# The first expert's down weights asked for after the first row gather has landed

### What does this kernel compute?

```python
hid = jax.nn.silu(jnp.einsum('nd,edf->nef', xt, w_gate)) * jnp.einsum('nd,edf->nef', xt, w_up)
hid = hid * combine.astype(hid.dtype)[..., None]      # zero but for the two chosen experts
y = jnp.einsum('nef,efd->nd', hid, w_down)            # 16 experts, d = 1024, f = 256
```

### Which lines change?

Down of expert 0 leaves its place between the h rows of tile 7 and the gate and up weights of expert 1. It is asked for in the pass of the 8 sample tokens (t is NT), between the writes of their x rows and of their h rows, after a wait of SP for the first row gather (`xg_in0` at 16).

```diff
                         sp.wait_ge(s["res_done"], TILES + t + 1)
                         sp.dma_start(drows(d_x2, t), xb[j % 2][0:rows[t], :]).then_inc(x_out[j % 2], 16)
+                        if t == NT:
+                            sp.wait_ge(s["xg_in0"], 16)
+                            load_expert(sp, 0, (2,))
                         sp.wait_ge(s["h_done"], j + 1)
                         sp.dma_start(drows(d_h3, t), hb[j % 2][0:rows[t], :]).then_inc(h_out[j % 2], 16)
                         if t == NT - 1:
-                            load_expert(sp, 0, (2,))
                             load_expert(sp, 1, (0, 1))
```

### What does the profiler show before the change?

One profiled execution on the slowest core, in us unless ns is written; L12 is line 12 of the kernel. 1 busy time (PEld: TensorE's weight loads), 2 busy tenths in 40 slices (PEclk: granted clock), 3 DMA queues, 4 the chain that ended last, 5 costly groups with the idle time before them and its releaser, 6 DMA issues.

```text
span 1057.6 us, 13937 instructions
## 1 busy us (share of the span) xinstructions
PE 1017.4 (96%) x5722; PEld 792.5 (75%) x5722; DVE 420.4 (40%) x773; ACT 366.0 (35%) x668; POOL 97.5 (9%) x108
## 2 busy tenths in 40 slices
PE   7998999999999989999999999999997999999995
PEld 6787987999999888888799988677774544444441
DVE  6933340344344537332313463433258311222222
ACT  6746241221222226311221187332222112445443
POOL 1000000000000000000000000000001122543444
PEclk9999999999999989999999999999998999999998
DMA  9661400111112225422436480642339969697831
GB/s 362 220 151 35 139 1 3 40 40 41 41 41 63 63 60 165 151 86 79 155 92 217 157 293 27 218 160 105 126 135 377 413 236 409 258 388 275 334 123 59
DMA packets 89450, 167.51 MB, mean 158 GB/s; under 512 B 20066, under 2 KB 61346, under 8 KB 82468
## 3 DMA queue, kind: packets, MB, share of 16 engines
q1 hardware_dynamic: 76420, 141.16, 38.1%
q0 software_dynamic: 12960, 25.39, 6.8%
HBM read 145.05 MB, written 43.29 MB: 178 GB/s over the span
## 4 chain that ended last, share of the span: by engine, by line
PE 90%; DVE 4%; ACT 3%; DMA 2%; issue 1%; POOL 0%; SPq 0%; POOLq 0%; ACTq 0%; DVEq 0%
PE G L1545 16%; PE G L1449 12%; PE G L1451 12%; PE G L1450 12%; PE G L863 11%; PE G L885 5%; PE G L867 3%; PE G L1825 2%; PE T L854 2%; PE T L1562 2%; PE G L890 1%; PE T L1803 1%; PE G L1532 1%; PE G L1803 1%; DMA arena<-in_cache_mem_v_dram 1%
## 5 line engine op out<-in xcount | busy, mean ns | idle before, releaser
L1449 PE MATMUL G<-act_hi,w_hi 128*128 128x344 f32 x672 | 220.1, 328 | 4.6 <-DVE w_lo L2208 4.0
L1451 PE MATMUL G<-act_hi,w_lo 128*128 128x344 f32 x672 | 216.2, 322 | 0.0
L1450 PE MATMUL G<-act_lo,w_hi 128*128 128x344 f32 x672 | 216.2, 322 | 0.0
L1545 PE MATMUL G<-wt,act_hi 128*128 128x512 f32 x512 | 142.5, 400 | 1.0 <-ACT arena L1945 0.6
L1449 PEld LDWEIGHTS G<-act_hi,w_hi 128*128 128x128 f32 x672 | 127.8, 190 | 7.4 <-DVE w_lo L2208 4.3
L1450 PEld LDWEIGHTS G<-act_lo,w_hi 128*128 128x128 f32 x672 | 127.8, 190 | 0.0
L1451 PEld LDWEIGHTS G<-act_hi,w_lo 128*128 128x128 f32 x672 | 127.8, 190 | 0.0
L863 PE MATMUL G<-wring,misc 128*128 128x512 f32 x256 | 114.4, 601 | 0.3 <-ACT misc L930 0.3
L1545 PEld LDWEIGHTS G<-wt,act_hi 128*128 128x128 f32 x512 | 94.2, 188 | 23.6 <-issue 1.6
L746 POOL DMA_INDIRECT misc<-d_h,tidx x20 | 20.9, 1046 | 858.5 <-DVE tidx L1108 796.6
L863 PEld LDWEIGHTS G<-wring,misc 128*128 128x128 f32 x256 | 48.2, 194 | 55.4 <-issue 55.4
(11 more groups left out here) (385 smaller groups left out, 1442.2 us busy)
## 6 DMA issues: line engine op xcount, KB each, us to landing
wring<-in_w_gate_dram SPq DMA_DIRECT2D x16, 1024.0 KB, 13.2
wring<-in_w_up_dram SPq DMA_DIRECT2D x16, 1024.0 KB, 15.2
wring<-in_w_down_dram SPq DMA_DIRECT2D x16, 1024.0 KB, 17.4
arena<-in_w_in_dram SPq DMA_DIRECT2D x24, 512.0 KB, 3.9
arena<-in_x_prompt_dram SPq DMA_DIRECT2D x16, 512.0 KB, 7.2
d_x<-arena SPq DMA_DIRECT2D x16, 512.0 KB
arena<-in_cache_mem_k_dram SPq DMA_DIRECT2D x8, 1024.0 KB, 6.1
arena<-in_w_k_dram SPq DMA_DIRECT2D x8, 512.0 KB, 6.4
```

Source lines behind the costliest of these rows:

```text
L1449: pe.matmul(out, a_hi, b_hi, start=first, stop=False)
L1450: pe.matmul(out, a_hi, b_lo, start=False, stop=False)
L1451: return pe.matmul(out, a_lo, b_hi, start=False, stop=last)
L1545: ins = pe.matmul(OUT[t % 2][0:r, c, :], a[:, k, c0:c0 + r], wt[:, j + half, c * 512:(c + 1) * 512], start=(k == 0 and half == 0 and a is ...
```

### What were the times without the change?

| | |
|---|---|
| time, median of 3 runs | 1058.12 us (1057.14 to 1059.66) |
| profiled execution: its own time, span | 1059.46 us, 1057.6 us |
| TensorE matmul busy | 1017.4 us, 96% of the span |
| chain that ended last | TensorE 90%, VectorE 4%, ScalarE 3%, DMA 2% |
| SP asks for gate and up of expert 0 | 787.01 and 787.40 us |
| SP asks for down of expert 0 | 791.94 us |
| SP asks for gate and up of expert 1 | 792.59 and 794.00 us |
| SP sends the x rows of the 8 sample tokens | 803.29 us |
| SP sends their h rows, then asks for down of expert 1 | 809.53 and 809.92 us |
| GpSimd issues the row gathers 0 and 1, then the x gathers 0 and 1 | 801.61, 803.10, 805.10 and 806.40 us |

### What was predicted before the run?

The end was taken to hang on the first row gather, then on down of expert 0: start 2.7 us later plus 0.3 us idling, about 3 us more, 1061.0 us, 8 times in 10 between 1058.3 and 1064.0.

### What happened to the run time?

New time over old: 1.0056, so slower.

| | before | after |
|---|---|---|
| time, median of 5 runs | 1059.66 us (1057.14 to 1061.08) | 1064.93 us (1063.47 to 1067.35) |
| ratio of after to before | | 1.0056, 95% interval 1.0035 to 1.0077 |
| span of the profiled execution | 1057.6 us | 1063.9 us |

A forecast was written before the change was run, and what follows sets the result against it.

The forecast's parts named there:

- the path moves from the gather to the load: First gate and up matmuls: down of expert 0 becomes what they wait for, start moving from 809.84 to about 812.5, 2.7 us later.
- the gather gets quicker by about 1.8 us: First row gather: 1 MB of down weights removed from in front, 2.5 us at 422 GB/s; lands near 806, not 807.8.
- the load lands 6.2 us after it is asked for: Down of expert 0: quickest load's 4.8 us plus 1 to 2 us for shared engines; asked near 806.3, lands near 812.5.
- longer idling costs 0.3 us more in the first block: First gate and up block: TensorE's clock already at 0.50, 1.2 GHz; the longer idling was given 0.3 us more.
- The sum: Whole kernel: start 2.7 us later plus 0.3 us for longer idling, about 3 us more, 1061 us.
- The way to the other side: First step: empty queues, gather lands in 3 us at 804.6, down 4.8 us after 804.9, matmuls start at 809.8; 1058 us.

### Why was the prediction right in its direction and wrong in its time?

**The main cause.** The kernel is 5.27 us slower (ratio 1.0056, 1.0035 to 1.0077) because the first step's gate and up matmuls wait on one semaphore for all three weight transfers of expert 0, and the last of them, the down weights, is now asked for only when the first row gather has landed. It takes 8.46 us to land, and the transposes that run meanwhile take 1.97 us of that; TensorE idles for 6.5 us. When the same kernel let the first gate and up matmuls wait for gate and up alone, with every transfer ordered as in the change, it took 1059.06 us, 0.9999 of the kernel before (0.9984 to 1.0014). The new wait of SP costs nothing by itself: with it, but the load in its old place, the kernel took 1058.21 us (0.9985, 0.9972 to 0.9997). Nor does a place further back: with the load asked for behind the second expert's gate and up, without the wait, it took 1058.92 us (0.9991, 0.9977 to 1.0006). The load at the exact place of the change, without the wait, was not run.

**That the path moves from the gather to the load: right.** It was said that a transfer that had landed long before becomes what the first step waits for. The chain of waits after has the load of 8.46 us where the transposes stood, and from the third step to the end of the span it is 223.4 us in place of 223.3.

**That the gather gets quicker by about 1.8 us: right.** It was expected to land 4.4 us after its issue (at 806 in place of 807.8, issued at 801.6); it took 4.52 us in place of 6.21. In all four other kernels that hold the down weights back until the gather has landed it took 4.54 to 4.69 us, and in the two that do not, 6.36 and 6.38. So the reading that the down weights ahead of it in full queues cost the gather their share was sound. In the kernel with the first step's wait split, where nothing waits for the load, the gain is kept: in its trace the third step starts 1.09 us earlier than before, counted from the gather's issue.

**That the load lands 6.2 us after it is asked for: the step that failed.** The prediction took the quickest load of the trace, 4.8 us, and added 1 to 2 us for about 1 MB of gathers still to come. The base was right: with nothing beside it the load took 4.83 us. The addition was not: the neighbours made it 8.46, so they cost 3.63 us where 1 to 2 had been put. What was still to come was not about 1 MB: from the load's request until it landed the gathers moved 1.50 MB, and weights asked for behind it some 0.5 MB more. Nor was 1 MB worth 1 to 2 us by the prediction's own rate: it put 2.5 us on the 1 MB that it took from in front of the gather, and at that rate, 422 GB/s, 1.5 MB are 3.6 us, near the 3.63 measured.

That it comes so near is in part luck, for the neighbours did not each cost their bytes. One at a time, from one trace each: with the second row gather alone beside it the load took 6.78 us, 1.95 more for 0.34 MB that the gather still had to move (0.8 us at 422 GB/s); with the weights asked for behind it as well 7.19; with the two x gathers and the third row gather as well 8.46. What the trace of the changed kernel shows is that the load stood behind gathers: from its request at 807.42 to 809.90 their queue moved 0.78 MB and SP's queue nothing, while a load with nothing beside it had moved its first 0.11 MB 1.7 us after it was asked for.

The Trainium skill says in "DMA: Bandwidth & Descriptors", section "Queues, rings and completion order", that each DMA engine goes round between the queue rows that it has work for, a whole packet at a time, while descriptors of one row are consumed in order. The trace of the changed kernel has the bytes of each queue but not of each engine, so it neither bears this out nor speaks against it: it shows the queues in turn, 0.78 MB of GpSimd's and nothing of SP's from 807.42 to 809.90, then 0.93 MB of SP's and 0.11 of GpSimd's from 810 to 812.5. That loads behind it in its own queue lengthened the load by only 0.41 us does not test the order within a row, since they were asked for 3.65 us after it.

**That longer idling costs 0.3 us more in the first block: not shown.** The block took 8.88 us in place of 8.76, and the clock was at 0.50, 1.2 GHz, in both kernels when it began. But with SP's wait alone added, where TensorE idles no longer than before, it took 9.04 us, and in the kernels that shortened the idling it took longer, not less: 9.48 to 9.90 us.

**The sum.** The start of the first gate and up matmuls was forecast 2.7 us later and is 4.80 us later against the gather's issue. With the load's 8.46 us in place of 6.2, 2.3 us more, and everything else as forecast, the sum would have come to 5.3 us in place of 3; the traces show 4.92 up to the third step, the medians 5.27. The time was off by more than that, 1064.93 us in place of 1061.0, because the forecast stood on 1058.12 us for the kernel before, the median of three runs, where five runs gave 1059.66 and 28 gave 1059.76: 1.5 us of the 3.9. On the base it was reckoned from, 5.27 us more would have been 1063.4 us, inside the range that ended at 1064.0.

**The way to the other side.** It was that behind empty queues the gather lands in 3 us and the load 4.8 us after its request, so that the matmuls start where they did. The load's figure holds: alone it took 4.83 us. The gather's does not: behind drained queues it took 4.52 to 4.69 us. And even that load lands after the transposes have ended: TensorE idles 2.87 us there.

### What carries over to other kernels?

A transfer may be asked for late only as far as its first real user starts late; look at which wait counts its semaphore, for a wait that gathers several transfers makes the last one asked for the one that is needed first. To clear the queues for an urgent transfer, split that semaphore first: the deferral then cost nothing (1059.06 us against 1059.76 before). And price a request that is made into traffic by all bytes that the other queues still have to move, at the rate that the trace shows: 1.50 MB of gathers stood beside this load, and 4.83 us became 8.46.

### What did the runs show of the hardware that was not expected?

**One gather cost a load more than its bytes, and the load's end ran far below the full rate.** In a variant of the changed kernel that held back all other gathers and loads, so that the second row gather alone was beside the load, the load lay between 805.50 and 812.28 us, 6.78 us where alone it took 4.83. The stretches of 1 us (us; busy us of PE, PEld, DVE, ACT and POOL; granted clock, DMA share, GB/s) show:

```profile
808.00:809.00 1.00, 0.00 (x0) 0.00 (x0) 0.97 (x3) 0.98 (x2) 0.00 (x0) 0.50 1.02 319
809.00:810.00 1.00, 0.00 (x0) 0.00 (x0) 0.83 (x6) 0.42 (x1) 0.00 (x0) 0.50 0.73 266
810.00:811.00 1.00, 0.00 (x0) 0.00 (x0) 0.83 (x6) 0.00 (x0) 0.00 (x0) 0.50 0.47 197
811.00:812.00 1.00, 0.00 (x0) 0.00 (x0) 0.86 (x5) 0.00 (x0) 0.00 (x0) 0.50 0.25 102
```

The DMA share runs out from 1.02 to 0.25 over three microseconds, while the load is still not whole. The gather is no longer there then: from 807.5 to 812.28 us only SP's queue moves, and it moves most of the load, which is 1 MB (queue: packets, MB, share of the 16 engines):

```profile
q1 hardware_dynamic: 149, 0.99, 56.9%
```

In a variant with nothing beside the load, asked for at 805.83 us, the stretches read:

```profile
808.00:809.00 1.00, 0.00 (x0) 0.00 (x0) 1.00 (x1) 0.98 (x2) 0.00 (x0) 0.50 1.02 434
809.00:810.00 1.00, 0.00 (x0) 0.00 (x0) 0.86 (x6) 0.75 (x1) 0.00 (x0) 0.50 0.94 389
810.00:811.00 1.00, 0.30 (x1) 0.30 (x2) 0.83 (x6) 0.00 (x0) 0.00 (x0) 0.50 0.14 29
```

There all of it ends at once, near 810. A share that falls little by little would fit engines that finish one after the other, with the load whole only when the last has finished; the traces do not show single engines, and why a gather on the other queue sets them apart so far was not tried.

**Part of an earlier start behind an idle stretch was lost again.** In three variants of the changed kernel that held gathers, and in two of them later loads too, back until the load had landed, it took 7.19, 6.78 and 4.83 us in place of 8.46, so TensorE's wait was shortened by 1.27, 1.68 and 3.63 us; the first gate and up block grew from 8.88 to 9.48, 9.53 and 9.90 us. So 0.6 to 1.0 us of each gain went back. The clock was at 0.50, 1.2 GHz, for longer: in the changed kernel, where the block began at 815.92, it reads 0.76 from 819 to 820 us; in the last of the three, where it began at 810.70, still 0.50 from 815 to 816. A wait is not needed for this: in the kernel with the split wait, where the block followed the transposes at once, it took 9.21 us, against 8.76 to 9.04 in the three kernels that ask for the load before the gather.
